# Making the first branch's half of seven output products inside the delta-rule scan

**Trace summary.** The page is one execution under the profiler, slowest core; times in us unless marked ns, Lnnn a source line. Parts: engine busy times, 40 slices in busy tenths (PEclk is TensorE's granted clock), DMA queues, the critical chain, the costliest instruction groups (busy, mean ns, idle before and its releaser), DMA issues. The chain is left out here.

```text
span 2454.8 us, 50670 instructions
## 1 busy us (share of the span) xinstructions
PE 2294.7 (93%) x22140; PEld 1417.6 (58%) x22140; DVE 1320.0 (54%) x2181; ACT 794.4 (32%) x1533; POOL 251.0 (10%) x280
## 2 busy tenths in 40 slices
PE   6999999999989988888887998999998999999898
PEld 4444456666644447887784443444685666756443
DVE  3320335553348756777774454555395666667514
ACT  4121222224455653443232222110101445465411
POOL 0000000000002211111221102341100000000000
PEclk8999999999989998999999998999999999999999
DMA  8100122122056654433325422111122100000233
GB/s 332 60 19 7 43 78 76 63 66 73 19 154 145 172 155 112 118 94 95 90 61 196 138 98 76 47 47 34 69 104 80 36 27 27 28 18 10 96 97 117
DMA packets 131866, 207.29 MB, mean 84 GB/s; under 512 B 15629, under 2 KB 95245, under 8 KB 128062
## 3 DMA queue, kind: packets, MB, share of 16 engines
q1 hardware_dynamic: 118398, 154.74, 20.2%
q0 software_dynamic: 13248, 49.32, 7.0%
HBM read 154.01 MB, written 50.01 MB: 83 GB/s over the span
## 5 line engine op out<-in xcount | busy, mean ns | idle before, releaser
L737 PE MATMUL psum<-arena,shared 128*128 128x512 f32 (+1 forms) x864 | 328.3, 524 | 1.5 <-PEq L223 1.5
L2861 PE MATMUL psum<-arena,second_shared 128*128 128x512 f32 (+1 forms) x640 | 282.3, 568 | 11.1 <-PEq L3682 6.4
L737 PEld LDWEIGHTS psum<-arena,shared 128*128 128x128 f32 x864 | 156.9, 191 | 108.5 <-issue 101.5
L2861 PEld LDWEIGHTS psum<-arena,second_shared 128*128 128x128 f32 x640 | 112.4, 195 | 77.0 <-issue 71.8
L1243 PE MATMUL psum<-shared,arena 128*128 128x512 f32 x320 | 150.0, 618 | 0.0
L2247 PE MATMUL psum<-shared,fin_mix 128*128 128x512 f32 x320 | 143.4, 601 | 2.9 <-POOL fin_mix L2380 2.9
L2247 PEld LDWEIGHTS psum<-shared,fin_mix 128*128 128x128 f32 x320 | 59.8, 192 | 75.0 <-issue 71.5
L1243 PEld LDWEIGHTS psum<-shared,arena 128*128 128x128 f32 x320 | 60.3, 196 | 73.3 <-issue 72.9
L841 ACT ACTIVATE shared<-psum 128x512 f32<-128x512 f32 (+1 forms) x48 | 25.2, 525 | 216.2 <-PE psum L737 216.2
L1842 PE MATMUL psum<-r_half,r_lower 64*64 64x32 f32 x3200 | 78.6, 225 | 13.5 <-issue 11.2
L1903 ACT COPY r_half<-psum 128x256 f32<-128x256 f32 x100 | 37.3, 373 | 162.0 <-PE psum L1833 161.7
(11 more groups left out here) (457 smaller groups left out, 4257.6 us busy)
## 6 DMA issues: line engine op xcount, KB each, us to landing
arena<-scratch_operands SPq DMA_DIRECT2D x152, 128.0 KB, 2.7
shared<-in_l_w_in SPq DMA_DIRECT2D x22, 512.0 KB, 4.0
scratch_spill<-shared POOLq DMA_DIRECT2D x16, 640.0 KB, 3.2
second_shared<-in_l_w_in SPq DMA_DIRECT2D x20, 512.0 KB, 3.9
scratch_operands<-arena POOLq DMA_DIRECT2D x14, 640.0 KB, 8.3
scratch_operands<-arena POOLq DMA_DIRECT2D x28, 320.0 KB, 11.3
shared<-in_l_mod_w SPq DMA_DIRECT2D x8, 1024.0 KB, 9.4
t_matrix<-in_transform SPq DMA_DIRECT2D x8, 1024.0 KB, 4.9
```

What stands on the lines that cost most here:

```text
L737: last = nc.tensor.matmul(p.psum[:, FILL + f % BANKS, 0:width], weight[:, q % PIECES, k, :], hT[:, k, at:at + width], start=(k == 0), stop ...
L2861: last = nc.tensor.matmul(bank[:, 0:width], w[:, kk, :], hT[:, kk, first:first + width], start=(kk == 0), stop=(kk == KT - 1))
```

**Starting point.**

| what | number |
|---|---|
| median of 3 runs | 2456.25 us (2454.78 to 2457.59) |
| the profiled execution's own time, and its span | 2456.63 us, 2454.8 us |
| busy shares of the span: TensorE, VectorE, ScalarE, GpSimd | 93%, 54%, 32%, 10% |
| first and last start of the half products (L1833), 20 rounds | 925.3 us, 1300.4 us |
| TensorE busy and its granted clock from 1040 to 1300 us (scan) | 226.03 us of 260, 0.98 |
| TensorE busy and its granted clock from 1375 to 1405 us (finish) | 30.00 us of 30, 1.00 |
| first and last start of VectorE's gating of a tile's products (L2443), 10 tiles | 1348.6 us, 1506.5 us |
| VectorE's idle time ahead of those ten, ended by the products | 35.7 us |

**Computes.**

```python
def rwkv_scan(inputs, S):
    def step(S, xs):
        r, v, kk, w, k, a = xs
        sa = jnp.einsum('bhvk,bhk->bhv', S, -kk)
        S = S * w[:, :, None, :] + sa[..., None] * (kk * a)[:, :, None, :] + v[..., None] * k[:, :, None, :]
        return S, jnp.einsum('bhvk,bhk->bhv', S, r)
...
def finish(pre, m_h, r_h, dtype):                       # of mixer_even
    m_y = heads_rmsnorm(from_heads(m_h), p['m_norm_g'], MLSTM_HEADS) * jax.nn.sigmoid(pre['mo']) * jax.nn.silu(pre['mz'])
    r_y = heads_layernorm(from_heads(r_h) + pre['bonus'], p['r_ln_w'], p['r_ln_b'], RWKV_HEADS, RWKV_LN_EPS) * jax.nn.silu(pre['rz'])
    return jnp.concatenate([m_y, r_y], axis=-1).astype(dtype) @ p['w_out']
...
x = x + gate[:, None] * y                               # of trunk_layer
```

**Modification.** In the last 14 of the 20 rounds (6 to 19), behind level 2's upper product, TensorE makes four more products in one run: one half (512 columns) of one tile's first-branch output product, for the tiles 3 to 9. ScalarE copies the result out of PSUM between its copies for levels 3 and 4, and SyncE stores it to DRAM. The stage behind the scan loads these 128x1024 parts, makes only the last 8 products of the tiles 3 to 9, and VectorE adds the part in an operation of its own, ahead of the gate. The rows of `w_out` for the first branch are now loaded during the scan, and two of the eight rows of the next modulation's weights at the start of the stage behind it. There, the first products of tiles 0 and 1 stand ahead of the shift-and-scale products, and the next gate's products stand in iterations 3 to 6 instead of 1 to 4.

```diff
-    SEMAPHORES_KEPT_FREE = 40
+    SEMAPHORES_KEPT_FREE = 52
...
+PARTS_FIRST_BATCH, PARTS_FIRST_TILE = 6, TILES - (20 - 6) // 2
+LATE_MOD_ROWS = (4, 5)
...
+                def store_part_out(u):
+                    t, n = unit_tile(u), u % 2
+                    sp.wait_ge(parts_copied, u + 1)
+                    sp.dma_start(parts_dram[t * P:(t + 1) * P, n * BANK:(n + 1) * BANK], part_out[:, :]).then_inc(p.parts_stored, 16)
...
+                def part_product(b, k):
+                    u = unit(b)
+                    if u < 0:
+                        return
+                    if k == 0:
+                        pe.wait_ge(keys_copied, 2 * b - 1)
+                        pe.wait_ge(mix_loaded, 16 * (u // 2 + 1))
+                        if u == 0:
+                            pe.wait_ge(out_rows_loaded, 16 * OUT_PARTS)
+                    last = nc.tensor.matmul(bank(KEYS[0]), mix_tile[:, k, :], out_rows[:, k, (u % 2) * BANK:(u % 2 + 1) * BANK],
+                                            start=(k == 0), stop=(k == WT - 1))
+                    if k == WT - 1:
+                        last.then_inc(parts_ready, 1)
...
                     upper_product(b, 2)
+                    for k in range(WT):
+                        part_product(b, k)
                     if ahead:
                         products(b + 1, 0)
                     half_product(b, 3)
...
+                def copy_part(b):
+                    u = unit(b)
+                    if u < 0:
+                        return
+                    act.wait_ge(parts_ready, u + 1)
+                    if u:
+                        act.wait_ge(p.parts_stored, 16 * u)
+                    nc.scalar.copy(part_out[:, :], bank(KEYS[0])).then_inc(parts_copied, 1)
...
                     if ahead:
                         copy_strict(b + 1, 1)
+                    copy_part(b)
                     copy_half(b, 4)
...
                 def first_products(t):
+                    if t >= PARTS_FIRST_TILE:
+                        return
...
                 turn_bonus(0)
-                shift_and_scale()
                 turn_bonus(1)
                 first_products(0)
+                turn_back(0)
+                first_products(1)
+                shift_and_scale()
                 turn_bonus(2)
                 turn_columns()
-                turn_back(0)
                 for i in range(TILES):
                     last_products(i)
...
-                    if 1 <= i <= 4:
-                        next_gate_products(2 * i - 2)
-                        next_gate_products(2 * i - 1)
+                    if 3 <= i <= 6:
+                        next_gate_products(2 * i - 6)
+                        next_gate_products(2 * i - 5)
...
+                    if t < PARTS_FIRST_TILE:
+                        nc.vector.tensor_tensor(out, products_of_tile, gate[:, region(t), :], ALU.mult).then_inc(sig["gated"], 1)
+                        dve.wait_ge(sig["gated"], t + 1)
+                    else:
+                        dve.wait_ge(parts_loaded[t % 2], 16 * ((t - PARTS_FIRST_TILE) // 2 + 1))
+                        nc.vector.tensor_tensor(out, products_of_tile, begun[:, t % 2, :], ALU.add).then_inc(sig["gated"], 1)
+                        dve.wait_ge(sig["gated"], t + 1)
+                        then(nc.vector.tensor_tensor(out, out, gate[:, region(t), :], ALU.mult))
```

More of the change, by code:

```diff
@@ L97, in __init__ @@
                         "operands": scratch("operands", [2, R_CHUNKS, P, 2, R_PAIRS, 2, R_CHUNK]),
-                        "gate": scratch("gate", [2, P, 2, D]), "x1": scratch("x1", [TOK, D]),
+                        "gate": scratch("gate", [2, P, 2, D]), "x1": scratch("x1", [TOK, D]), "parts": scratch("parts", [TOK, D]),
                         "z": scratch("z", [P, LAT // P, W]), "query_log": scratch("query_log", [GATE_ROWS, TOK])}
-        self.stages, self.in_use, self.free = 0, [], 144
+        self.stages, self.in_use, self.free = 0, [], 143
         self.x1_stored = [nc.alloc_semaphore(name=f"x1_stored{i}") for i in range(2)]
@@ L116, in __init__ @@
         self.masks_loaded = nc.alloc_semaphore(name="r_masks_loaded")
+        self.parts_stored = nc.alloc_semaphore(name="r_parts_stored")
         self.psum = ctx.enter_context(nc.psum_tensor("psum", [P, 8, BANK], F32))
@@ L1558, in stage_rwkv_scan @@
     ITEMS = 2 * R_PAIRS
-    PARTS, STORE_PARTS, NEXT_PARTS, V_FIRST, WINDOWS = 4, 4, 8, 10 * C, R_CHUNKS // 2
+    PARTS, STORE_PARTS, OUT_PARTS, NEXT_PARTS, V_FIRST, WINDOWS = 4, 4, 8, 8, 10 * C, R_CHUNKS // 2
+    EARLY_MOD_ROWS = [k for k in range(KT) if k not in LATE_MOD_ROWS]
+    unit = lambda b: b - PARTS_FIRST_BATCH
+    UNITS = B - PARTS_FIRST_BATCH
+    unit_tile = lambda u: PARTS_FIRST_TILE + u // 2
     BEFORE_NEXT = 2 * J + 2 * STORE_PARTS + PARTS
@@ L1592, in stage_rwkv_scan @@
     y_added = p.semaphore("r_y_added")
+    out_rows_loaded = p.semaphore("r_out_rows_loaded")
+    mix_loaded = p.semaphore("r_mix_loaded")
+    parts_ready = p.semaphore("r_parts_ready")
+    parts_copied = p.semaphore("r_parts_copied")
     chain = p.semaphore("dve_chain")
@@ L1614, in stage_rwkv_scan @@
         state = sb("state", [P, J, C])
+        mix_tile, part_out = sb("mix_tile", [P, WT, P]), sb("part_out", [P, BANK])
         y_turned = sb("y_turned", [P, 2, J, C])
@@ L1659, in store_bonus_part, with load_out_part @@
                     sp.dma_start(bonus_dram[R_PAIRS - 1, rows], rate[rows, 1, :]).then_inc(p.last_bonus_stored, 16)
-                def load_next_part(n):
+                def load_out_part(n):
                     if n == 0:
@@ L1667, in load_next_part @@
                         sp.wait_ge(p.last_bonus_stored, 16 * PARTS)
-                    k, e = divmod(n, NEXT_PARTS)
-                    if n == NEXT_PARTS * (KT - 2):
+                    k, e = divmod(n, OUT_PARTS // WT)
+                    rows = slice(e * P * WT // OUT_PARTS, (e + 1) * P * WT // OUT_PARTS)
+                    sp.dma_start(out_rows[rows, k, :], p.dram["l0_w_out"][k * P:(k + 1) * P][rows]).then_inc(out_rows_loaded, 16)
+                def load_next_part(n):
+                    i, e = divmod(n, NEXT_PARTS)
+                    k = EARLY_MOD_ROWS[i]
+                    if k >= KT - 2 and e == 0:
                         sp.wait_ge(v_turned, WINDOWS)
@@ L1672, in load_next_part, with load_mix_tile @@
                     sp.dma_start(next_weights(k)[rows], next_view[rows, k, 0:2 * D]).then_inc(next_loaded, 16)
+                def load_mix_tile(t):
+                    if t == PARTS_FIRST_TILE:
+                        for i in range(3):
+                            sp.wait_ge(p.mix_stored[i], 16 * len(range(i, TILES, 3)))
+                    sp.dma_start(mix_tile[:, :, :], mix[0:WT, :, t * P:(t + 1) * P].rearrange("k p t -> p k t")).then_inc(mix_loaded, 16)
+                def store_part_out(u):
+                    t, n = unit_tile(u), u % 2
+                    sp.wait_ge(parts_copied, u + 1)
+                    sp.dma_start(parts_dram[t * P:(t + 1) * P, n * BANK:(n + 1) * BANK], part_out[:, :]).then_inc(p.parts_stored, 16)
                 def behind():
@@ L1682, in behind @@
                         store_bonus_part(n - 2 * J - 2 * STORE_PARTS)
-                    elif n < BEFORE_NEXT + KT * NEXT_PARTS:
-                        load_next_part(n - BEFORE_NEXT)
+                    elif n < BEFORE_NEXT + OUT_PARTS:
+                        load_out_part(n - BEFORE_NEXT)
+                    elif n < BEFORE_NEXT + OUT_PARTS + len(EARLY_MOD_ROWS) * NEXT_PARTS:
+                        load_next_part(n - BEFORE_NEXT - OUT_PARTS)
                 for s in range(R_EARLY, 4):
@@ L1700, in _ @@
                         sp.wait_ge(half_ready, TOP * b + n)
+                        if n == 1 and unit(b) >= 1:
+                            store_part_out(unit(b) - 1)
+                        if n == TOP and ahead and unit(b + 1) >= 0 and unit(b + 1) % 2 == 0:
+                            if unit(b + 1):
+                                sp.wait_ge(parts_ready, unit(b + 1))
+                            load_mix_tile(unit_tile(unit(b + 1)))
                         if ahead and n <= PARTS:
@@ L1717, in _ @@
                     behind()
-                sp.wait_ge(next_loaded, 16 * KT * NEXT_PARTS)
-                for i in range(3):
-                    sp.wait_ge(p.mix_stored[i], 16 * len(range(i, TILES, 3)))
+                store_part_out(UNITS - 1)
+                sp.wait_ge(next_loaded, 16 * len(EARLY_MOD_ROWS) * NEXT_PARTS)
+                sp.wait_ge(p.parts_stored, 16 * UNITS)
             @block.tensor
@@ L1751, in turn_keys @@
                             pe.wait_ge(keys_copied, 2 * b - 1)
+                        if lane == 0 and unit(b) >= 0:
+                            pe.wait_ge(parts_copied, unit(b) + 1)
                         if lane == 1:
@@ L2114, in _, with stage_finish @@
                     update_state(B - 1, lane)
```

(75 more changed lines are left out.)

2 lines of the change are left out of this document (1 added, 1 removed).

**After the run.** New time over old: 1.0120, so slower.

The changed kernel took 2484.44 us (median of 4 runs, 2483.62 to 2492.02) against 2456.92 us for the kernel before, measured beside it. The ratio is 1.0120, with a 95% interval of 1.0099 to 1.0141, so it is slower by 27.5 us. The profiled execution is the slowest of the four: 2492.02 us, span 2490.1 us.

What follows compares the result with a forecast made beforehand. TensorE was taken to bound both the scan and the stage behind it. From 2456 us, the scan adds 41 us and the stage behind gives back 23 us: 2474 us, slower, with a range of 2458 to 2489 us.

Steps and rivals of the forecast that it cites:

- The scan's price: Scan, rounds with a run: four output products cost 3.6 us, about 0.7 us is taken back, so a round grows 2.9 us.
- Its sum of 41 us: Scan: growth of 2.9 us a round over 14 rounds, 41 us in all.
- What was to be won back in the scan: Later in each round: about 0.7 us back, from 1.2 us of issue gaps ahead of level products and VectorE's earlier transposes.
- the 3.6 us of the sum: Scan, each run: four output products of two 0.45 us records each cost TensorE 3.6 us.
- The strongest way to the other side: Instruction supply catches up in the run: scan grows only 14 us, stage behind saves 26, 2444 us; faster by over 0.2%: 0.10.
- the term that was mis-sized: Stage behind the scan: each of seven late tiles saves about 3.1 us and not 7.2 us, 22 us in all.
- the reordered start: Start of the stage behind the scan: the new order gains 1 or 2 us.
- a loop of 13.7 us: Late tile: last products 7.2, turning back 1.1, ScalarE's shift 1.5, low copies 2.2, high transposes and bonus 1.7 us.
- VectorE, which the forecast held to be equally binding: Late tiles: VectorE's serial work with the added 1.2 us operation comes to about as much as the 13.7 us loop.

**Why the forecast was right in direction, and which terms were off.**

**The main cause.** The change moves 56 output products (112 records of 0.43 to 0.45 us, 50 us) from one stage into another, and both stages are bound by TensorE before the change. The scan pays for them nearly in full: 13 rounds with a run grew by 38.4 us, 2.95 us each, with TensorE's busy time up by 42.4 us and its idle time down by only 4.0 us. The stage that lost them gives back a third: its seven late tiles (3 to 9) went from 122.7 to 106.0 us. With three of the four products of every run left out and everything else of the change kept, the kernel took 2460.8 us, ratio 1.0007 instead of 1.0120, and the growth of its scan was 22.7 instead of 50.2 us. So most of the price is the products' time in the scan, and not the copy, the store, the loads or the waits. Why TensorE was granted a clock of 0.94 in that kernel's 13 rounds, against 0.98 in the kernel before, is open; by the growth of its busy time beyond the one product, that is worth some 10 us.

**The scan's price: right per round.** The forecast was 2.9 us for each round with a run, since the half product behind it starts as soon as TensorE is free. Measured are 2.95 us. Its sum of 41 us is less sure: the scan grew by 50.2 us in the profile, and by 45.4 us in that of a kernel with the same scan (403.0 against 357.6 us), but the profiled execution is 7.6 us slower than the median, and by the estimate from the median the scan grew by about 42 us. What the profile has beyond 41 us is mostly a term that the forecast did not have, the granted clock. The first run followed an issue gap of 1.92 us, its clock fell to the lower level, 1.2 GHz, for part of it (0.50 from 1052 to 1056 us), and that round grew by 7.9 us. The rounds ahead of the first run took 3.9 us more in that profile, at a granted clock of 0.95 instead of 1.00; their products are unchanged, and why the clock differed was not isolated.

**What was to be won back in the scan: named rightly, sized by luck.** The forecast took back 0.7 us a round, from issue gaps and from VectorE's transposes being done sooner. The issue gaps fell by 3.9 us in 13 rounds, 0.3 us each. The rest of the difference is that four products add 3.26 us of busy time (42.4 / 13) instead of the 3.6 us of the sum. VectorE gave next to nothing: TensorE's waits for it were 1.5 us in the 13 rounds and became 0.7 us. The strongest way to the other side was that the run would let the instruction supply catch up and win nearly all of 2.6 us of idle time a round (it was 32.3 / 13 = 2.5 us). That mechanism is real, but one block does not bring it about: with the same four products in four places of the round the issue gaps fell from 20.8 to 2.5 us, and the kernel took 2472.5 us (ratio 1.0053). Two places left 10.8 us of gaps, and one block at another level left 20.3 us and took 2483.5 us.

The Trainium skill, "Runtime: NRT & Kernel Launch", section "Instruction fetch mechanics", says that instructions are refilled in blocks of 256 over a queue of the sequencer's own, at a cost that is mostly hidden. This trace agrees on the block (the rows in the last section) but not on the cost: 24.7 us of gaps in 244.7 us were not hidden. My reading is that a block of wide products covers only the refill in which it falls; the kernels with one, two and four places (20.8, 10.8 and 2.5 us of gaps) fit that.

**The stage behind: the term that was mis-sized.** The forecast let seven tiles save 3.1 us each, 22 us, and the reordered start 1 or 2 us. Measured are 16.7 us in the tiles, and a start that is 3.2 us longer: 13.4 us instead of 23 us. Those 9.6 us are about as much as the 9.5 us by which the whole forecast, 18 us slower, fell short of 27.5 us. For a late tile the forecast added up a loop of 13.7 us: last products 7.2, turning back 1.1, ScalarE's shift and low copies 3.7, high transposes and bonus 1.7 us. The last two intervals, which have no bonus, are 13.8 us, but by luck: the products take 8.8 us there, turning back 1.1, the way through ScalarE to the high transposes 3.2 (four copies overlap, 14.4 / 9 = 1.6 us busy a tile and not 4 x 0.557 = 2.2 us), and the high transposes 0.8 us. With the granted clock at 1.00 the same work took 11.8 us, in the kernel with the wait filled that is told below. The step that failed is the one that counted the work left in the late tiles at full clock. In each late tile TensorE waits 2.4 to 2.5 us for ScalarE's low copies, the granted clock falls to 0.90 on average, and what follows is slow: a tile's last products take 8.6 to 8.8 instead of 7.1 us in three of the seven tiles. The next gate's products stand in the other four; they take 10.3 us in all, against 1.9 us a tile at full clock. Of those groups of gate products three stood in the same seven intervals of the kernel before, and the change put all four there; these four intervals took 16.3, 16.4, 14.8 and 16.4 us. With the bonus's turning and the gate's products put into that wait, and no work left out, the kernel took 2473.6 us (ratio 1.0053), the seven intervals fell to 90.2 us and the clock was 0.98. TensorE was busy for 79.1 us in them instead of 88.2 us, with the same 586 records: the clock was worth 9.1 us. The four low copies of ScalarE remain in the loop, and TensorE still waits for them in three of the seven intervals. VectorE, which the forecast held to be equally binding, allowed 12.0 us.

**The start.** The forecast gave the reordered start a gain of 1 or 2 us. With the first products of tile 1 ahead of the shift-and-scale products, they no longer cover tile 1's shift and gate: TensorE waits 2.0 us for them. With that one step put back, the way from the end of the scan to the gating of the third tile took 81.5 instead of 85.4 us, though the time of the whole kernel (ratio 1.0103) can't tell it.

**What to carry to other kernels.**

Moving work from one stage that TensorE bounds to another, as here, can gain only if the receiving stage has idle time of the kind that the work can fill, and the giving stage has no second loop just below the first; look for that second loop, with the other engines' durations in it, before you count what leaves. Where the idle time is issue gaps between dense small matmuls, put wide matmuls in several places of the stretch instead of in one run; here that took back 16 of the 27.5 us, and the change still lost. A stage that is relieved to the point where TensorE waits may lose part of the gain to a lower granted clock, and short work put into the wait gives it back, here another 16 us. The two remedies were not run together, so whether the change can win with both is open.

**What the runs showed of the hardware.**

**The issue gaps stand at boundaries of 256 instructions.** The timeline of TensorE in the kernel before, from one issue gap to the next:

```profile
1167.09 0.54 PE L1842 MATMUL psum<-r_half,r_lower 64*64 64x32 f32 x20 [0.31 <-issue]
...
1167.56 1.16 PE L1743 MATMUL psum<-arena 64*128 64x128 f32 x16
...
1168.65 0.67 PE L1833 MATMUL psum<-r_inv,r_strict_t 64*64 64x32 f32 x32
...
1169.15 0.95 PE L1780 MATMUL psum<-r_uv,r_prod 64*64 64x64 f32 x26
...
1169.90 0.25 PE L1842 MATMUL psum<-r_half,r_lower 64*64 64x32 f32 x2
1169.94 0.23 PE L1780 MATMUL psum<-r_uv,r_prod 64*64 64x64 f32 x2
...
1169.98 0.23 PE L1842 MATMUL psum<-r_half,r_lower 64*64 64x32 f32 x2
1169.99 0.23 PE L1780 MATMUL psum<-r_uv,r_prod 64*64 64x64 f32 x2
...
1170.03 0.23 PE L1842 MATMUL psum<-r_half,r_lower 64*64 64x32 f32 x2
1170.05 0.22 PE L1780 MATMUL psum<-r_uv,r_prod 64*64 64x64 f32 x2
1170.09 0.51 PE L1842 MATMUL psum<-r_half,r_lower 64*64 64x32 f32 x22
...
1171.04 0.30 PE L1842 MATMUL psum<-r_half,r_lower 64*64 64x32 f32 x4 [0.44 <-issue]
```

From 1167.09 us to the gap are 20 + 16 + 32 + 26 + 12 + 22 = 128 matmuls, each with its weight load: 256 instructions in 3.95 us. Nearly all gaps of this scan lie a multiple of 128 matmuls from the one before, give or take a few up to 15, since not every boundary has one. A DMA queue that the profile labels instruction agrees. In the 13 rounds it carried 60 packets and 0.98 MB, 16 KB each, and 15,112 records of matmuls and weight loads are 59 times 256. That the queue is TensorE's is inferred from this count:

```profile
q8 instruction: 60, 0.98, 1.8%
```

A round of about 580 matmuls has four to five such boundaries. Over the 13 rounds, 256 instructions take 4.1 us with 24.7 us of gaps (244.7 us for 15,112 records), and 4.5 us with 2.5 us of gaps when the wide products are spread (266.4 us for 15,311 records). That a refill takes about as long as 256 of these instructions is my reading of these numbers; its transfers were not timed.

**A gap of 2 us can cost more than 2 us.** In the kernel with one product in each run, the granted clock fell to 1.2 GHz behind a gap of 2.57 us and the round took 24.3 us, against 18.5 us for the next one at a clock of 1.00. That is 5.8 us for one gap (4.4 us against the slowest of its rounds at 1.00). The same happened to the first run of the changed kernel behind a gap of 1.92 us, while many gaps of 1.3 us and less left the clock at 1.00. The length of the gap alone does not decide it: in the kernel before, the clock fell behind a gap of 1.54 us (0.60 from 1064 to 1068 us) and stayed at 1.00 behind one of 2.09 us (at 1119 us).
